# A transformer layer on eight cores: a query-weight chunk asked for sooner, the first gather from the best pair of ranks, and part of the last gate's weights behind the gathers

**Profile.** The page is one execution under the profiler, slowest core; times in us unless marked ns, Lnnn a source line. Parts: engine busy times, 40 slices in busy tenths (PEclk is TensorE's granted clock), DMA queues, the critical chain, the costliest instruction groups (busy, mean ns, idle before and its releaser), DMA issues.

```text
span 273.6 us, 3456 instructions; the slowest of 8 cores (269.2 to 273.6 us)
## 1 busy us (share of the span) xinstructions
PE 176.7 (65%) x1318; PEld 92.1 (34%) x1318; DVE 126.7 (46%) x318; ACT 60.6 (22%) x143; POOL 54.8 (20%) x61
## 2 busy tenths in 40 slices
PE   0069799899999989999997710005757533333344
PEld 0017476686666875666222200001111100000011
DVE  0441833846164241210372089735399554444562
ACT  1724801743231250001052210020011000000003
POOL 2000400424000100000000027721067555000000
PEclk9999989998899999988999995555965555555555
DMA  7999999999999999995999999999999999999990
GB/s 195 305 337 351 342 330 357 315 346 340 335 307 354 313 365 340 326 314 180 348 317 340 337 326 360 339 339 341 346 339 352 334 334 316 340 333 337 343 332 30
DMA packets 12391, 87.80 MB, mean 321 GB/s; under 512 B 1796, under 2 KB 2084, under 8 KB 4184
## 3 DMA queue, kind: packets, MB, share of 16 engines
q1 hardware_dynamic: 7176, 52.99, 57.8%
q0 software_dynamic: 4912, 33.56, 36.0%
q10 hardware_dynamic: 288, 1.05, 1.2%
HBM read 87.46 MB, written 0.13 MB: 320 GB/s over the span
## 4 chain that ended last, share of the span: by engine, by line
DMA 41%; PE 39%; DVE 12%; issue 3%; POOL 2%; SPq 1%; ACT 1%; DVEq 0%; POOLq 0%; ACTq 0%
DMA place<-in_uv,ab 14%; DMA ada<-in_all 10%; DMA place<-in_all 9%; DMA place<-in_uv,expert 8%; PE PB L1131 7%; PE PB L945 7%; PE PB L1001 5%; PE PB L1003 4%; PE PB L1002 4%; PE PB L1063 2%; PE PB L975 2%; DVE place L911 2%; PE PB L1208 2%; PE PB L1142 2%; PE PB L1073 2%
## 5 line engine op out<-in xcount | busy, mean ns | idle before, releaser
L1208 PE MATMUL PB<-place,bias 128*32 128x256 f32 x256 | 33.9, 621 | 67.8 <-DVE bias L904 63.8
L911 DVE CUSTOM_DVE_ANT_0 place<-place,kT 128x1024 f32<-128x1024 f32 x32 | 39.2, 1226 | 26.8 <-DMA place<-in_uv,expert 26.3
L423 POOL DMA_INDIRECT place<-in_uv,expert x30 | 32.0, 1068 | 45.9 <-issue 18.0
L945 PE MATMUL PB<-ada,cS 128*32 128x512 f32 x192 | 28.4, 677 | 18.0 <-DMA ada<-in_all 18.0
L1208 PEld LDWEIGHTS PB<-place,bias 128*32 128x32 f32 x256 | 7.7, 139 | 93.3 <-issue 93.3
L1001 PE MATMUL PB<-h_hi,wk_hi 128*128 128x512 f32 (+1 forms) x64 | 24.8, 388 | 0.9 <-DVE h_lo L630 0.9
L1003 PE MATMUL PB<-h_hi,wk_lo 128*128 128x512 f32 (+1 forms) x64 | 24.1, 376 | 0.0
L1002 PE MATMUL PB<-h_lo,wk_hi 128*128 128x512 f32 (+1 forms) x64 | 23.9, 373 | 0.0
L580 ACT ACTIVATE gelu<-dots 128x1 f32<-128x1 f32 x32 | 6.5, 203 | 77.5 <-DVE dots L911 75.1
L1131 PE MATMUL PB<-place 128*128 128x384 f32 (+1 forms) x64 | 19.0, 459 | 0.0
L1001 PEld LDWEIGHTS PB<-h_hi,wk_hi 128*128 128x128 f32 x64 | 12.9, 202 | 5.7 <-issue 2.5
(11 more groups left out here) (181 smaller groups left out, 222.5 us busy)
## 6 DMA issues: line engine op xcount, KB each, us to landing
ada<-in_all SPq DMA_DIRECT2D x24, 1024.0 KB, 15.1
place<-in_all SPq DMA_DIRECT2D x8, 2048.0 KB, 20.2
place<-in_all SPq DMA_DIRECT2D x10, 512.0 KB, 18.8
place<-in_all SPq DMA_DIRECT2D x1, 4096.0 KB, 19.0
place<-in_all ACTq DMA_DIRECT2D x2, 512.0 KB, 8.0
place<-in_all SPq DMA_DIRECT2D x1, 1024.0 KB, 24.1
place<-in_uv,expert POOLq DMA_INDIRECT x30, 28.4
out_dram<-kTn SPq DMA_DIRECT2D x1, 128.0 KB, 1.7
```

What stands on the lines that cost most here:

```text
L423: nc.gpsimd.indirect_dma_start(out=gather_buffer(s % GBUF), out_offset=None, in_=uv_d[:, :], in_offset=bass.IndirectOffsetOnAxis(ap=expert ...
L911: v.tensor_tensor_reduce(products, gather_buffer(s % GBUF)[:, 0:D], h2, 1.0, 0.0, ALU.mult, ALU.add, accum_out=dots[:, s:s + 1]).then_inc( ...
L945: last = mm(PB[bank][groups[g], :], cS[:, c, :], ada[:, n % RING, g, :], start=(half == 0), stop=(half == 1))
L1208: last = mm(PB[4][groups[g], 0:T], wS[:, s % 4, :], gather_buffer(s % GBUF)[:, D + T * g:D + T * (g + 1)], start=(s == 0), stop=(s == SLOT ...
```

**Old kernel.**

- median of 3 runs, slowest core: 274.05 us (273.81 to 274.44)
- the profiled execution's own time: 275.43 us
- its span on the slowest core (core 1): 273.6 us
- spans of the eight cores: 269.2 to 273.6 us
- PE, DVE, ACT, POOL busy: 65%, 46%, 22%, 20% of the span
- DMA: 87.80 MB, mean 321 GB/s, 9 tenths or more busy in nearly every slice
- HBM: 87.46 MB read, 0.13 MB written

**Computes.**

```
mod = silu(c) @ w_ada + b_ada                  # 6 pieces of 1024: sh1, sc1, gt1, sh2, sc2, gt2
h   = rmsnorm(x) * (1 + sc1) + sh1             # latent tokens; the context tokens alike
y   = concat(neighbourhood_attention(h), differential_attention(h)) @ w_out
x1  = x + gt1 * rmsnorm(y, g1)
h2  = rmsnorm(x1, g2) * (1 + sc2) + sh2
s   = (h2 @ w_q) . keys                        # 8 heads, 2 halves, 128 keys each
top 16 of each half -> 256 sums of pairs -> best 16 -> experts = i * 128 + j, gates = softmax
out = x1 + gt2 * rmsnorm(sum_k gates_k * gelu(h2 . u[expert_k]) * v[expert_k], g3)
```

**Modification.** Five things are done, the first four of them in the code of the load order and its users.

1. `wq` is cut into six loads (`WQ_PARTS`): chunk 0, chunk 1, chunks 2-3, 4-5, chunk 6, chunk 7. Chunk 1 (1 MB) is now issued after `pT_done` 3, ahead of the wait for `ph_done`; chunk 0 stays behind it.
2. The keys are loaded as two halves of 512 KB, one per set of heads, each with its own semaphore.
3. `best_pair` (two small VectorE operations) computes rank 0 of set 0 from the first of each sorted list, and slot 0 is gathered from it; slot 1 waits for the full call of `experts`.
4. The weights of the last gate are laid out so that `gate_part` writes the gate straight into the output's layout in `PB[6]` and `PB[7]`. Seven of eight chunks, the bias and the spread gain row are done by TensorE before slot 0; VectorE only copies the gain (after slot 2). The last chunk (1/8 of these weights, 512 KB) comes as two loads of 256 KB that GpSimd issues behind the last gather, and TensorE uses them behind slot 31.
5. The final step works on two halves of 128 columns: multiply by reciprocal and gate, add, store, for each half.

```diff
+WQ_PARTS = [(0, 1), (1, 2), (2, 4), (4, 6), (6, 7), (7, 8)]
+GATE_EARLY = 4
+GATE_LATE = [(7, 0), (7, 1)]
...
             load_ada(2 * SH2, 2 * SH2 + 2)
+            sp.wait_ge(pT_done, 3)
+            load_wq(1)
             sp.wait_ge(ph_done, NC)
             load_wq(0)
...
-            load_wq(2)
-            load_wq(3)
-            sp.dma_start(keys.rearrange("p r n -> p (r n)"), at["keys"]).then_inc(keys_loaded, 16)
+            for k in range(3, len(WQ_PARTS)):
+                load_wq(k)
+            for e in range(2):
+                sp.dma_start(keys[:, PH * e:PH * (e + 1), :].rearrange("p r n -> p (r n)"), at[f"keys{e}"]
+                             ).then_inc(keys_loaded[e], 16)
...
-            sp.wait_ge(out_ready, 1)
-            sp.dma_start(out_d, fo[:, :]).then_inc(out_stored, 16)
+            for h in range(2):
+                sp.wait_ge(out_ready, h + 1)
+                sp.dma_start(out_d[:, P * h:P * (h + 1)], fo[:, P * h:P * (h + 1)]).then_inc(out_stored, 16)
...
-                if s % TOP8 == 0:
-                    pool.wait_ge(expert_ready, s // TOP8 + 1)
+                if s == 1 or s % TOP8 == 0:
+                    pool.wait_ge(expert_ready, s // TOP8 + 1 + (s > 0))
...
+            def load_gate(k):
+                c, h = GATE_LATE[k]
+                pool.dma_start(gate_weights(c)[:, c % 2, h, :], at[f"gate{k}"]).then_inc(gate_loaded[k], 16)
+
+            pool.wait_ge(ada_used, 2 * GT2)
             for k in range(2):
                 gather_part(SLOTS - 1, 2 * HALVED - 1 + k, D + k * D // 2, 4, v_gathered[HALVED - 1 + k])
+            for k in range(2):
+                load_gate(k)
...
+            def best_pair():
+
+                own.wait()
+                own.link(v.scalar_tensor_tensor(expf[:, 0, 0:1], ijf[:, 0, 0:1], float(NK), ijf[:, 1, 0:1],
+                                                ALU.mult, ALU.add))
+                v.tensor_copy(expert[:, 0:1], expf[:, 0, 0:1]).then_inc(expert_ready, 1)
...
                 if s == 2:
-                    for b in (GT2, GT2 + 1):
-                        ada_rows(b, late_bank(b)[0])
-                        late(b)
+                    dve.wait_ge(bc_done, GT2 - GT1 + 1)
+                    v.tensor_copy(gg2[:, :], PB[0][:, 0:T]).then_inc(late_ready, 1)
...
-            v.scalar_tensor_tensor(fo[:, :], fo[:, :], arms[:, 3:4], x1s[:, :], ALU.mult, ALU.add
-                                   ).then_inc(out_ready, 1)
+            for h in range(2):
+                cols = slice(P * h, P * (h + 1))
+                dve.wait_ge(gate_done, h + 1)
+                own.link(v.scalar_tensor_tensor(fo[:, cols], fo[:, cols], arms[:, 3:4], PB[6 + h][:, 0:P],
+                                                ALU.mult, ALU.mult))
+                v.tensor_tensor(fo[:, cols], fo[:, cols], x1s[:, cols], ALU.add).then_inc(out_ready, 1)
...
+            def gate_part(c, h):
+
+                for g in range(REP):
+                    last = mm(PB[6 + h][groups[g], 0:P], cS[:, c, 0:1].to_broadcast([P, NQ]),
+                              gate_weights(c)[:, c % 2, h, P * g:P * (g + 1)], start=(c == 0), stop=(c == NC - 1))
+                return last
...
-                if s == 0:
-                    for b in (GT2, GT2 + 1):
-                        late_block(b)
+            gate_late(0).then_inc(gate_done, 1)
             pe.wait_ge(fsq_done, 1)
+            pe.wait_ge(late_ready, 5)
             mm(PB[0][:, 0:1], rep, stat[:, S_F:S_F + 1], start=True, stop=True).then_inc(fsum_done, 1)
+            gate_late(1).then_inc(gate_done, 1)
```

More of the change, by code:

```diff
@@ L1151, in _ @@
             pe.wait_ge(attT_ready, 2)
-            for k in range(2):
-                pe.wait_ge(wo_loaded[k], 16)
+            pe.wait_ge(wo_loaded, 32)
             for half in range(2):
@@ L1177, in _ @@
             for c in range(NC):
-                pe.wait_ge(wq_loaded[c // 2], 16)
+                pe.wait_ge(wq_loaded[[first <= c < last for first, last in WQ_PARTS].index(True)], 16)
                 for g in range(REP):
```

119 lines of the change are left out of this document (73 added, 46 removed).

**Forecast.** Bound taken: the DMA stream of 87.8 MB per core, its holes and the tail. 275.43 - 0.45 - 0.45 = 274.5 for the profiled execution; the same difference from 274.05 gives 273.1, range 271.6 to 274.0.

**Effect.** The edit hardly moved the run time (-0.34%).

| | before | changed |
|---|---|---|
| median of 20 runs, slowest core | 274.15 us (273.39 to 274.79) | 273.34 us (272.10 to 274.62) |
| ratio of the times | | 0.9966, 95% interval 0.9955 to 0.9977 |
| profiled execution, own time and span | 275.43, 273.6 us | 273.71, 271.9 us |
| spans of the eight cores | 269.2 to 273.6 us | 268.9 to 271.9 us |

The change is 0.93 us faster by the ratio (0.81 by the medians); the forecast was 0.95 under the 274.05 of its runs. The sum came out where it was put, but the steps behind it did not: one term was taken from an execution that is not the usual one, one was put at nothing and is not, and one was too large. That the total was right is in good part luck.

What follows compares the result with a forecast made beforehand.

Steps and rivals of the forecast that it cites:

- Term one: Chunk 1 of wq issued ahead of the ph_done wait: ada18 lands sooner, -0.45 us, ends 0 and -3.3.
- the hole moves ... most of it stays: On core 1 the DMA hole shifts from 123-126.5 to about 129.7-132 us, because TensorE sets ada18's issue.
- the same difference: Final sum: the saving worked out on the profiled execution is taken off the runs' median 274.05, giving 273.1.
- The first rival: Hole near ada18 closes, as it starts far sooner than 2.2 us: 270.3, half of it 272; chance 0.13.
- best_pair and the pieces, at nothing: First gather issued near 157 to 158 instead of 162.15, but costed at nothing because the DMA stream is full.
- the cover: At the first gather: 4 MB of ada20 to ada23 queued behind the keys, 12 us of streaming from about 155.
- the slack at slot 15: Slot 15's gather must be issued by about 211 and was issued at 188.86, leaving 20 us.
- Gate ahead of slot 0, at nothing: Gate matmuls moved before slot 0 and VectorE's saved waiting lie inside 20 us of slack, so value 0.
- Term two: Tail after the gathers: 512 KB moved behind them, longer end, smaller second store; -0.45 us, ends +0.3 and -1.1.
- Gate pieces within 0.2 us of slot 31 and the reciprocal not waiting for them: Signs at the end: first gate piece's matmuls directly behind slot 31, reciprocal not held up by a gate piece.
- The rival on the other side: Tail: late gate pieces each pay their completion one after another, second store 2.3 us later, 275.4; chance 0.09.

Runs made afterwards that it cites:

- e13: Changed kernel with wq chunks 0 and 1 both issued only after att_done, to make the first hole deep; ratio to the kernel before 1.0084.
- e1: Kernel before with only wq chunk 1 issued sooner, ahead of the wait for ph_done; ratio to the kernel before 0.9996.
- e2: Changed kernel with wq chunk 1 put back behind the wait for ph_done; ratio to the kernel before 0.9978.
- e4: Changed kernel without best_pair, on the second chip; ratio to the kernel before 1.0008.
- e12: Changed kernel without best_pair, on the third chip; ratio to the kernel before 1.0005, median 278.40 us.
- e11: Changed kernel run again without an edit, on the third chip; ratio to the kernel before 0.9966, median 276.79 us.
- e3: Changed kernel with the last eighth of the gate's weights loaded early by SyncE and used ahead of slot 0; ratio to the kernel before 1.0000.

**Why the prediction came out as it did.**

**What bounds the kernel.** Right: a stream, its holes, and the tail. e13 shows that a hole costs about its own length.

**Term one, -0.45 for chunk 1.** The step that failed is "the hole moves ... most of it stays". Nearly all of it closed (0.5 us left of the 2.3 on core 2, and idle no more than 0.01 us on any core), yet the gain is not 3.3 either: alone it is 0.18 us (0.14) in the mean (e1).

Why it closed stands in rows that I did not read against each other. I took the instant of `ada18`, 129.73, as the one that TensorE sets. It lies 26.43 us behind `ada16` (103.30), and core 1's granted clock was low in that stretch, as the 0.81 in the earlier trace rows shows. It was 0.81 from about 117 to 131 us, between the two levels of 1.2 and 2.4 GHz, with TensorE busy without a pause before it and in it. Core 2 of the same execution had 1.00. TensorE's matmuls and the stretch on core 1, then the same and SyncE's issues on core 2:

```profile
109.79 14.44 PE L1131 MATMUL PB<-place 128*128 128x384 f32 x48
124.16 4.41 PE L1142 MATMUL PB<-place 128*32 128x128 f32 x192
...
116.00:130.00 14.00, 14.00 (x238) 9.23 (x240) 1.70 (x6) 1.42 (x4) 0.55 (x1) 0.82 0.74 248
```

```profile
108.40 13.11 PE L1131 MATMUL PB<-place 128*128 128x384 f32 x48
121.45 3.74 PE L1142 MATMUL PB<-place 128*32 128x128 f32 x192
...
116.00:130.00 14.00, 13.36 (x254) 7.85 (x256) 2.81 (x9) 1.42 (x4) 0.56 (x1) 1.00 0.95 342
...
101.91 1.67 SPq L303 DMA_DIRECT2D ada<-in_all  x2
121.55 0.33 SPq L339 DMA_DIRECT2D place<-in_all  x1
126.15 1.63 SPq L303 DMA_DIRECT2D ada<-in_all  x2
```

The two products take 18.85 us on core 1 and 16.85 on core 2. On core 2 `ada18` comes 24.24 us behind `ada16`, and 24.24 or 24.25 us on all eight cores of the changed kernel, where the clock was 1.00. With that distance my own sum leaves no hole: `ada18` at 127.55, its first byte 2.2 us later at 129.75, the chunks through at 129.7.

Why so little is gained is the other half: the hole of 3.35 us belonged to the one profiled execution. Carrying "the same difference" from it to the median was the fault, as that median had little of it. This too shows in the clock. Over 60 to 100 us that profile has a granted clock of 0.93 on cores 0 to 3 and 0.97 on cores 4 to 7, and each of the thirteen other profiles has 1.00 on every core; so TensorE presumably came late to the product L1131 for that reason (`ada16` at 102.6 us in the mean of its cores, 101.1 in e2). That the low clock made the hole is read from these rows; no run sets the clock. The first rival's outcome came true, but by another way and not at its price: on core 2 `ada18` was issued at 128.57 and the chunks ahead of it still streamed to about 130.5, so it never met an empty queue.

**best_pair and the pieces, at nothing.** This failed. "The stream is full there ... so no byte moves sooner" was read from an execution whose stream came late to that place because of its deep first hole, and it counted 4 MB of `ada20` to `ada23` in the queue, where the change leaves 3.5. I put the cover at 12 us of streaming counted from about 155, that is to 167, and the gather at 162.15 with 2.2 us until its first byte, 164.4: the margin in the very rows was under 3 us, and the change itself used up 1.56 us of it by moving 512 KB, plus what the first hole gave. I checked the slack at slot 15 (20 us) and not at slot 0. e4, e12 and e11 price the step at 0.47 us in the mean and 1.4 us for the slowest core, as what is lost without it.

**Gate ahead of slot 0, at nothing.** No experiment tests it alone; VectorE's pause behind slot 2 is gone, and from 197 us on (core 2) it waits for gathers.

**Term two, -0.45 for the tail.** Right in its mechanism; both terms were too large. Bytes: -1.4 forecast, 0.88 to 1.16 measured by e3. Growth of the tail: +0.95 with the shorter store, +0.6 measured. Net -0.3 to -0.55 for the forecast's -0.45. Gate pieces within 0.2 us of slot 31 and the reciprocal not waiting for them: as forecast.

**The sum.** In the mean of the cores on the third chip it is -0.57 us; on the slowest core, which is the metric, -1.02. With e3's +0.31 less the 0.6 of its tail, the front (chunk 1, `best_pair`, smaller pieces) has about -0.3 in the mean, and the tail about -0.3. The rest of the slowest core's gain is spread: the slowest core stood 1.5 us above the mean before and 1.1 after (e11), and 2.0 without `best_pair` (e12). The forecast had term one's 0.45 in the wrong part. It was right in total by luck: chunk 1 brought less than its term, and `best_pair`, put at nothing, kept the gain of the other parts from being lost.

**The rival on the other side**, pieces that land one by one, did not happen. The rule that I had set beside it (the Trainium skill, page "DMA: Bandwidth & Descriptors", section "Rules for kernel authors", which asks for 1 MiB or more per DMA) is not borne out here for pieces that have long been queued. Core 2 after, stretches as the queue ends:

```profile
263.00:264.00 1.00, 0.00 (x0) 0.00 (x0) 0.73 (x1) 0.00 (x0) 0.00 (x0) 0.50 0.96 389
264.00:265.00 1.00, 0.35 (x4) 0.23 (x8) 0.73 (x3) 0.45 (x2) 0.00 (x0) 0.50 0.51 205
```

The last four pieces are 256 KB each, 1 MB or 2.7 us at 389 GB/s, and the stream keeps that rate until about 264.5. Behind it only 25 to 57 GB/s flow to 266.5, when the gate piece's matmuls begin: some 2 us in all, once for all pieces and not once for each, close to the 1.75 of before that I had worked out.

**What stays open.** Whether chunk 1 sooner is worth 0.3 us in the changed kernel or nothing; how often an execution of the kernel before has the deep first hole (one of its two profiles does, and the runs without a profile show no clock by stretch); and what the pieces of `wq` and the keys bring, which no run took away alone.

**What to carry to other kernels.**

Set the profiled execution's own time beside the runs before taking a term from it: if it lies outside them, its deepest hole may be what makes it special, and then it is not there to be won in the median. Compare the granted clock of the stretch across cores before taking an instant as one that TensorE sets: here 26.43 us at a clock of 0.82 were 24.24 at 1.00. Where two chains meet (here the end of one queue and the start of another), every edit ahead of the meeting point is worth only what the other chain allows, so check each such point, not only the one with the most slack, and move both together. Where the metric is the slowest of several cores, a rare hole on one core counts by its full length, though the mean hardly shows it.

**What the runs showed of the hardware that was not expected.**

In 168 to 180 us of the changed kernel TensorE has its gate matmuls ready with data landed, and still issues them one at a time, 1 to 2 us apart, with "issue" as what ended the wait. Core 2, group of that stretch (busy and mean ns, then idle time before and its reasons) and two rows of its timeline:

```profile
L1011 PE MATMUL PB<-ada,cS 128*32 128x128 f32 x16 | 3.6, 402 | 9.4 <-issue 8.2 <-DMA ada<-in_all 1.2
```

```profile
172.76 0.37 PE L1011 MATMUL PB<-ada,cS 128*32 128x128 f32 x1 [1.70 <-issue]
...
177.71 0.37 PE L1011 MATMUL PB<-ada,cS 128*32 128x128 f32 x1 [1.75 <-issue]
```

VectorE pauses in the same stretch (1.35 us before 172.79, 1.60 before 174.89, 1.64 before 177.02), and so it does in the kernel before (1.28 us before 177.51 and 1.29 before 181.15 on core 1). That the engines were short of instructions while the gathers filled the queues is a reading of "issue", not shown by an experiment. The stream shows no loss from it there (idle -0.11 us in 154 to 174).

The chips differ by more than the change: before took 274.15 us beside the changed kernel in the result and 278.0 beside it in e11, and the changed kernel's eight cores moved 338 and 334 GB/s on average from 20 to 150 us, 272 and 262 in the first 20 us, but 337 and 336 from 200 to 240. By these rates the slower chip loses some 1.9 us from 20 to 150 and 0.6 in the first 20; from 150 to 200 it is 340 against 334 GB/s, another 0.9 us. So of the 3.9 us between the mean spans (274.08 and 270.15) most is lost while weights stream, and hardly any in the gathers alone. The ratio was 0.9966 both times.
